# Latent attention: VectorE takes the first half of a pair's output before the next pair's second query head is finished

## The diff under test

The output half of head 0 is no longer taken at the start of the next round but inside `heads_ready`, after the keys of both heads and ahead of the second query head's product with the cosine and its sum. `pair_out` keeps the half of head 1 and the split. The first call of `heads_ready` has no output to take; after the last pair both halves are taken as before.

```diff
+                def out_scaled(u, e):
+                    own = slice(64 * e, 64 * e + 64)
+                    dve.drain()
+                    dve.wait_ge(s_mrec, 2 * u + e + 1)
+                    dve.tensor_tensor(m_of[own, :], ps[own, 3 * e, :], m_rec[own, :], ALU.mult).then_inc(s_mod, 1)
+
-                def heads_ready(w, par):
+                def heads_ready(w, par, out=True):
                     q_turned(w, 0)
                     q_ready(par, 0)
                     q_turned(w, 1)
                     k_ready(w, par, 0).then_inc(s_mq, 1)
                     k_ready(w, par, 1)
+                    if out:
+                        out_scaled(w - 1, 0)
                     q_ready(par, 1).then_inc(s_mq, 1)
...
                 def pair_out(u):
-                    for e in range(2):
-                        own = slice(64 * e, 64 * e + 64)
-                        dve.drain()
-                        dve.wait_ge(s_mrec, 2 * u + e + 1)
-                        dve.tensor_tensor(m_of[own, :], ps[own, 3 * e, :], m_rec[own, :], ALU.mult).then_inc(s_mod, 1)
+                    out_scaled(u, 1)
                     split(tile_of(a_hi, u), tile_of(a_lo, u), m_of).then_inc(s_mix, 1)
...
-                heads_ready(0, 0)
+                heads_ready(0, 0, False)
...
                 pair(7, 1, True, False)
+                out_scaled(7, 0)
                 pair_out(7)
```

## What the kernel has to compute

```python
def mla_layer(h, w_dqkv, q_lora_norm, w_uq, kv_lora_norm, w_ukv,
              q_nope_norm, q_rope_norm, k_nope_norm, k_rope_norm, w_o):
    cq, ckv, k_rope = jnp.split(h @ w_dqkv, [MLA_Q_RANK, MLA_Q_RANK + MLA_KV_RANK], axis=-1)
    q = (rms_norm(cq, q_lora_norm) @ w_uq).reshape(bsz, seqlen, H, MLA_NOPE + MLA_ROPE)
    q_nope, q_rope = jnp.split(q, [MLA_NOPE], axis=-1)
    kv = (rms_norm(ckv, kv_lora_norm) @ w_ukv).reshape(bsz, seqlen, H, MLA_NOPE + MLA_V)
    k_nope, v = jnp.split(kv, [MLA_NOPE], axis=-1)
    q_nope = rms_norm(q_nope, q_nope_norm)
    q_rope = apply_rope(rms_norm(q_rope, q_rope_norm), cos[:, None, :], sin[:, None, :])
    k_nope = rms_norm(k_nope, k_nope_norm)
    k_rope = apply_rope(rms_norm(k_rope, k_rope_norm), cos, sin)
    # per block of 128 queries, causal:
    s = (q_nope @ k_nope^T + q_rope @ k_rope^T) * scale
    p = jax.nn.softmax(jnp.where(mask, s, -jnp.inf), axis=-1)
    o = p @ v
    return o @ w_o
```

## Baseline

| | |
|---|---|
| time, median of 3 runs | 2872.66 us (2872.24 to 2876.25) |
| profiled execution, its own time | 2872.49 us |
| its span in the trace | 2870.7 us |
| busy share of the span: PE / PEld / DVE / ACT / POOL | 99% / 80% / 47% / 20% / 64% |
| share of the chain that ended last: PE / DVE / POOL | 93% / 3% / 1% |
| granted TensorE clock | 1.00 in each stretch of the attention |
| busy in 865 to 1065 us: PE / DVE / ACT / POOL | 195.0 / 142.9 / 99.3 / 51.4 us |

### One profiled run, no edit

The page is one execution under the profiler, slowest core; times in us unless marked ns, Lnnn a source line. Parts: engine busy times, 40 slices in busy tenths (PEclk is TensorE's granted clock), DMA queues, the critical chain, the costliest instruction groups (busy, mean ns, idle before and its releaser), DMA issues.

```text
span 2870.7 us, 36274 instructions
## 1 busy us (share of the span) xinstructions
PE 2843.9 (99%) x13440; PEld 2310.8 (80%) x13440; DVE 1339.0 (47%) x1570; ACT 569.2 (20%) x843; POOL 1840.8 (64%) x1814
## 2 busy tenths in 40 slices
PE   9999999999999999999999999999999999999999
PEld 6778888888877678888888888888888777788887
DVE  5765555414457755414444324453244555553241
ACT  4550221000125531000111101210001445300000
POOL 5557548777762138777776566677777544677775
PEclk9999999999999999999999999999999999999999
DMA  4112212232220112232232222222322111122322
GB/s 147 68 59 88 74 59 103 89 109 102 81 90 30 37 34 98 89 109 88 86 134 74 79 98 74 74 102 89 109 83 92 70 65 52 68 94 89 108 93 90
DMA packets 39590, 242.34 MB, mean 84 GB/s; under 512 B 4400, under 2 KB 4784, under 8 KB 17744
## 3 DMA queue, kind: packets, MB, share of 16 engines
q1 hardware_dynamic: 38304, 237.19, 23.8%
q10 hardware_dynamic: 1200, 3.96, 0.4%
HBM read 239.04 MB, written 2.10 MB: 84 GB/s over the span
## 4 chain that ended last, share of the span: by engine, by line
PE 93%; DVE 3%; POOL 1%; ACT 1%; DVEq 1%; issue 1%; DMA 0%; ACTq 0%; SPq 0%; POOLq 0%
PE ps L403 68%; PE ps L436 12%; PE ps L1365 1%; PE ps L1320 1%; PE ps L1171 1%; PE ps L1402 1%; PE ps L1382 1%; POOL w_lo L710 1%; PE ps L1415 1%; PE ps L1397 1%; PE ps L1190 1%; PE ps L1202 1%; PE ps L1310 1%; POOL w_hi L722 0%; PE ps L1060 0%
## 5 line engine op out<-in xcount | busy, mean ns | idle before, releaser
L722 POOL CAST w_hi<-raw 128x512 fp32r<-128x512 f32 (+1 forms) x905 | 666.5, 752 | 1016.7 <-PE ps L403 821.5
L710 POOL TENSOR_TENSOR w_lo<-raw,w_hi 128x512 fp32r<-128x512 f32 (+1 forms) x905 | 1221.3, 1361 | 0.1
L403 PE MATMUL ps<-h_hi,w_hi 128*128 128x512 f32 x1904 | 747.4, 393 | 1.9 <-DVE h_lo L1912 1.1
L403 PE MATMUL ps<-h_hi,w_lo 128*128 128x512 f32 x1904 | 741.8, 390 | 0.0
L403 PE MATMUL ps<-h_lo,w_hi 128*128 128x512 f32 x1904 | 741.6, 389 | 0.0
L403 PEld LDWEIGHTS ps<-h_hi,w_hi 128*128 128x128 f32 x1904 | 357.8, 188 | 77.8 <-issue 3.6
L403 PEld LDWEIGHTS ps<-h_hi,w_lo 128*128 128x128 f32 x1904 | 357.7, 188 | 75.0
L403 PEld LDWEIGHTS ps<-h_lo,w_hi 128*128 128x128 f32 x1904 | 357.9, 188 | 73.8 <-issue 0.7
L403 PE MATMUL ps<-a_hi,w_hi 128*128 128x512 f32 x816 | 319.1, 391 | 2.2 <-issue 1.4
L403 PE MATMUL ps<-a_hi,w_lo 128*128 128x512 f32 x816 | 317.5, 389 | 0.0
L403 PE MATMUL ps<-a_lo,w_hi 128*128 128x512 f32 x816 | 317.5, 389 | 0.0
(11 more groups left out here) (326 smaller groups left out, 3600.4 us busy)
## 6 DMA issues: line engine op xcount, KB each, us to landing
raw<-weights SPq DMA_DIRECT2D x169, 1024.0 KB, 4.9
raw<-weights SPq DMA_DIRECT2D x64, 704.0 KB, 4.0
raw<-weights SPq DMA_DIRECT2D x12, 512.0 KB, 3.6
raw<-weights SPq DMA_DIRECT2D x4, 768.0 KB, 4.2
x<-x_in SPq DMA_DIRECT2D x8, 256.0 KB, 6.4
x_out<-x SPq DMA_DIRECT2D x8, 256.0 KB, 5.2
scr<-phase_ret ACTq DMA_DIRECT2D x1, 1536.0 KB, 7.9
scr<-phase_mla ACTq DMA_DIRECT2D x1, 640.0 KB, 6.6
```

The lines of the kernel that those rows point to most:

```text
L403: mm = pe.matmul(out_ap, a, b, start=(i == 0 and not begun), stop=(i == n - 1 and ended))
L710: pool.tensor_tensor(w_lo[:, slot, parts[j]], raw[:, slot, parts[j]], w_hi[:, slot, parts[j]].bitcast(F32), ALU.subtract).then_inc(s_split ...
L722: pool.tensor_copy(w_hi[:, slot, piece], raw[:, slot, piece]).then_inc(s_hi[j], 1)
```

## On the chip

Change in run time: -0.15%.

| | before | after |
|---|---|---|
| time, median of 20 runs | 2876.11 us (2871.92 to 2879.82) | 2870.69 us (2867.31 to 2873.54) |
| ratio, 95% interval | | 0.9985 [0.9979, 0.9991] |
| profiled execution, its own time | 2872.49 us | 2873.44 us |
| its span, mean granted clock | 2870.7 us, 0.998 | 2871.6 us, 0.996 |
| chain that ended last: PE / DVE / POOL | 93% / 3% / 1% | 95% / 2% / 1% |

The kernel is faster by 0.15%, which is 4.3 us of 2876.1, with an interval from 2.6 to 6.0 us. The two medians lie 5.4 us apart, inside that interval. The three runs that the prediction started from (2872.66) lay at the low end of what the kernel before does.

What follows compares the result with a forecast made beforehand. The prediction took TensorE to bound the kernel. Gains of 2.7 us at three turns and 1.2 us at the turn to pair 7 summed to 3.9 us, taking 2872.7 to 2868.8 us, with a range of 2866.0 to 2871.6.

Steps and rivals of the forecast that it cites:

- That TensorE bounds the kernel, so that a removed wait is kept to the end: Whole kernel: TensorE, busy nearly all the time after the attention, should keep the 3.9 us gain to the end.
- 0.9 us at each of three turns (to pairs 1, 3 and 5): Attention turns without value projections: the whole stall for the first output half goes, between 0.68 and 1.08 us each, 2.7 together.
- The price: At a common short turn the second query head ends 0.75 us later, about 939.6, before TensorE wants it at about 940.0.
- 1.2 us at the turn to pair 7: There the 3.3 us stall goes, but TensorE then waits for the second query head, ending near 1039.9; about 1.2 us gained.
- The sum, 3.9 us: Whole gain in the attention: 2.7 us at three turns plus 1.2 us at the turn to pair 7.
- "Within 0.2%", with 0.85: Whole time: chance 0.85 of ending within 0.2% of the kernel before; faster by more 0.12, slower by more 0.03.
- The absolute time, 2868.8 us: Whole kernel: likeliest time, 2872.7 less 3.9 us, 0.14% less.
- Slower, by a second head that is late at every turn: Rival: VectorE, waiting for inverted sums, delays it at all seven turns, some 0.9 us each, about 2879 us; slower by over 0.2%: 0.03.

## Looking back

### What the prediction had right, and the step that failed

A turn is TensorE's step from one pair of heads to the scores of the next; the turns to pairs 1, 3, 5 and 7 have no value projections in them. The layer's stretch is the time from its first score matmul to the first matmul of its output projection.

**What made the kernel faster.** After the change TensorE no longer waits for VectorE to take the first head's output before block 3 of the next pair's first head. Before, it waited four times, 5.0 us by the matmuls. The layer's stretch fell from 193.4 to 188.6 us. With the operation moved at only these four turns it took 188.6 us too. With it moved at only the other three turns (to pairs 2, 4 and 6) the time was that of the kernel before (ratio 1.0001 [0.9992, 1.0010]) and the four waits stayed. That shows the cause.

**That TensorE bounds the kernel, so that a removed wait is kept to the end.** Right: 4.9 us gained in the layer's stretch, and 4.3 us (2.6 to 6.0) in the time over 20 runs.

**0.9 us at each of three turns (to pairs 1, 3 and 5).** Right: 0.95 us each. The price, a second head that is ready 0.7 us later, fitted as forecast: at the turn to pair 3 it was ready at 942.69 and TensorE asked for it at 943.21, 0.5 us to spare where 0.4 had been forecast.

**1.2 us at the turn to pair 7.** This is the step that failed: it was 1.99 us. The prediction said that the second head would end 0.75 us later, as one more operation of 0.7 us stood before it. Measured from TensorE's first score matmul of that turn, it ended at 3.58 us before and at 3.61 after. GpSimd's subtractions, which make the low parts of the weights, ran there, and VectorE's operations on two tensors in SBUF ended 0.55 us after each subtraction, in both orders. The moved operation reads PSUM and ran in 0.68 us inside a subtraction, in time that VectorE's next operation lost in any case. With GpSimd's split kept away from this turn the wait all but vanished in the old order (2.52 us between the two heads' first matmuls in place of 5.66), so GpSimd was the cause. With the change and the split kept away it took 2.46 us in place of 3.67, so GpSimd is also what was left of the wait. The prediction had seen GpSimd beside VectorE but charged the moved operation in full. The Trainium skill, in "SBUF — State Buffer", section "SBUF: two separate sides", states that the port pair which VectorE and GpSimd share is an exclusive lock, taken for a whole instruction, and that a VectorE operation with two SBUF inputs contends for it with a GpSimd operation that reads SBUF. The trace agrees: such VectorE operations took 1.66 and 1.60 us beside the subtractions in place of 0.69, and the one with a PSUM input 0.68.

**The sum, 3.9 us.** It was 4.9 us in the layer's stretch. Of the 1.0 us between them the turn to pair 7 has 0.8.

**"Within 0.2%", with 0.85.** The middle of the result is 0.15%, but its interval, 0.09% to 0.21%, leaves out zero: this is a small gain that 20 runs resolve and not a change without effect. To forecast a gain of 3.9 us and give the chances only by bands around no change was to say less than the sum did.

**The absolute time, 2868.8 us.** Measured 2870.7 us. The difference was taken from 2872.66 us, the median of three runs, while 20 runs of the same kernel have their median at 2876.1 us. From there the same sum would have given 2872.2. That the measured time still lay in the range, which ended at 2871.6, is in part luck: the starting point was 3.5 us too low, and a gain 1.5 us larger than forecast (5.4 us by the medians) made up for part of it.

**Slower, by a second head that is late at every turn.** It didn't come. At the turns with value projections VectorE did wait for the inverted sums, 0.63 us at the turn to pair 4 in this row of the timeline after the change, and TensorE still took 2.45 us there, as before.

```profile
964.22 0.68 DVE L2290 TENSOR_TENSOR scr<-ps,scr 64x512 f32<-64x512 f32 x1 [0.63 <-ACT scr L1761]
```

### What to carry to other kernels

Where TensorE waits for one of several results of a busy helper engine, ask in which order it needs them: taking the one that was ready first, at a price that still fits in the other's slack, took 4.9 us off the layer here with no work removed. Before an added operation is charged in full, see what its neighbours are waiting for: beside a GpSimd operation, one that reads PSUM can be free for VectorE, as at the turn to pair 7. And look for the engine that made the helper late: keeping one weight split of GpSimd away from one turn was worth 3.2 us of the layer's stretch in the old order, and 1.4 us of it on top of the change, of which the whole time showed only the first (2873.25 us against 2876.36, and 2870.45 against 2870.69).

### What the runs showed of the hardware

- VectorE's operations on two SBUF tensors took up to 1.66 us beside GpSimd's subtractions in place of 0.69, and ended 0.54 to 0.55 us after the subtraction each time, in four cases of two kernels. With one operand in PSUM the operation kept its 0.68 us.
- A wait can cost more than its length. In one execution, with the output half moved only at the turns to pairs 2, 4 and 6, TensorE stood idle for 2.95 us, the granted clock fell to its lower level right after, and the turn took 6.81 us and the stretch 196.3 in place of 5.66 and 193.4. In the kernel before, with a wait of the same length (2.94 us), the clock stayed at 1.00. Over 33 runs the old kernel reached 2880.0 us at most. With this one wait taken away by holding GpSimd's split back, over 11 runs, the lowest time fell by 3.3 us (2872.22 to 2868.92) and the highest by 5.9 (2880.02 to 2874.08). That fits falls of the clock which the wait sets off in some executions. Only one such fall was seen in a trace, so how often they come stays open.

TensorE's rows at the end of these two waits, first the one behind which the clock fell, then the one of the kernel before:

```profile
1041.58 2.08 PE L1171 MATMUL ps<-scr 128*128 128x512 f32 x2 [2.95 <-DVE scr L2290]
```

```profile
1039.95 1.12 PE L1171 MATMUL ps<-scr 128*128 128x512 f32 x2 [2.94 <-DVE scr L2312]
```
